# Bias products of the block choice on four 32-row groups of the array

**Profile.** The page is one execution under the profiler, slowest core; times in us unless marked ns, Lnnn a source line. Parts: engine busy times, 40 slices in busy tenths (PEclk is TensorE's granted clock), DMA queues, the critical chain, the costliest instruction groups (busy, mean ns, idle before and its releaser), DMA issues.

```text
span 2123.0 us, 42259 instructions; the slowest of 8 cores (2117.8 to 2123.0 us)
## 1 busy us (share of the span) xinstructions
PE 1956.0 (92%) x12914; PEld 946.1 (45%) x13144; DVE 1026.1 (48%) x1966; ACT 842.2 (40%) x1276; POOL 664.5 (31%) x641
## 2 busy tenths in 40 slices
PE   2778888999998999999998998899999999999997
PEld 1334444444444444444443344444444444444443
DVE  2568665342355343434566876544325534434343
ACT  2655455656454111111335654555665311111110
POOL 1475201010124444444455430010102443333334
PEclk9899999999999999999999999999999999999999
DMA  9866621010145435344541044101002421313112
GB/s 177 199 96 95 105 46 41 2 41 2 41 80 95 75 54 87 50 81 65 125 130 51 21 84 78 41 2 41 2 20 62 100 50 21 60 21 60 21 71 89
DMA packets 36942, 136.94 MB, mean 65 GB/s; under 512 B 4864, under 2 KB 4992, under 8 KB 29568
## 3 DMA queue, kind: packets, MB, share of 16 engines
q0 software_dynamic: 21936, 85.11, 25.2%
q1 hardware_dynamic: 14800, 49.13, 7.0%
HBM read 202.00 MB, written 17.32 MB: 103 GB/s over the span
## 4 chain that ended last, share of the span: by engine, by line
PE 82%; issue 5%; DVE 4%; DMA 3%; POOL 2%; ACT 2%; DVEq 0%; POOLq 0%; ACTq 0%; SPq 0%
PE PS L1032 21%; PE PS L1024 20%; PE PS L997 10%; PE PS L889 6%; PE PS L1005 5%; PE PS L1014 5%; PE PS L963 4%; PE PS L941 3%; DMA SB<-w_ada 3%; PE PS L937 2%; PE PS L909 2%; PE PS L876 1%; PE PS L895 1%; DVE SB L1312 1%; POOL SB L1468 1%
## 5 line engine op out<-in xcount | busy, mean ns | idle before, releaser
L1476 POOL TENSOR_TENSOR SB<-SB 128x512 f32<-128x512 f32 x320 | 407.1, 1273 | 1092.3 <-DVE SB L1394 998.6
L1032 PE MATMUL PS<-SB 128*128 128x512 bf16 x2005 | 478.1, 379 | 4.5 <-DVE SB L1400 1.8
L1024 PE MATMUL PS<-SB 128*128 128x512 bf16 x2000 | 478.0, 380 | 2.8
L1132 ACT ACTIVATE SB<-PS 128x512 f32<-128x512 f32 x256 | 152.5, 597 | 676.3 <-PE PS L1024 674.3
L1119 ACT ACTIVATE SB<-PS 128x1024 bf16<-128x1024 f32 (+3 forms) x382 | 329.4, 914 | 162.2 <-PE PS L941 107.5
L1400 DVE SCALAR_TENSOR_TENSOR SB<-PS,SB 128x512 bf16<-128x512 f32 x256 | 177.0, 691 | 405.6 <-ACT SB L1132 405.6
L1032 PEld LDWEIGHTS PS<-SB 128*128 128x128 bf16 x2048 | 199.9, 98 | 244.4 <-issue 4.7
L1394 DVE TENSOR_TENSOR SB<-PS,SB 128x512 f32<-128x512 f32 x320 | 220.8, 691 | 172.2 <-PE PS L1032 111.8
L1024 PEld LDWEIGHTS PS<-SB 128*128 128x128 bf16 x2048 | 196.6, 98 | 230.5 <-issue 2.4
L997 PE MATMUL PS<-SB 128*128 128x512 bf16 x1002 | 239.7, 381 | 11.4 <-ACT SB L1119 3.5
L889 PE MATMUL PS<-SB 128*128 128x512 bf16 x796 | 212.3, 389 | 6.0 <-ACT SB L1086 2.9
(11 more groups left out here) (114 smaller groups left out, 1600.3 us busy)
## 6 DMA issues: line engine op xcount, KB each, us to landing
SB<-x SPq DMA_DIRECT2D x32, 512.0 KB, 8.5
SB<-w_up POOLq DMA_DIRECT2D x16, 1024.0 KB, 10.1
SB<-w_down POOLq DMA_DIRECT2D x16, 1024.0 KB, 10.0
SB<-w_ada POOLq DMA_DIRECT2D x24, 512.0 KB, 8.8
SB<-w_ada POOLq DMA_DIRECT2D x48, 256.0 KB, 3.9
SB<-w_kvq POOLq DMA_DIRECT2D x8, 1024.0 KB, 12.0
SB<-w_gate POOLq DMA_DIRECT2D x8, 1024.0 KB, 10.8
xsp<-SB SPq DMA_DIRECT2D x16, 512.0 KB, 3.0
```

Source lines behind the costliest of these rows:

```text
L1024: ins = e.matmul(ps(it.t.b, 512), w[:, k, fc:fc + 128], h[:, k], start=k == 0, stop=k == 7)
L1032: ins = e.matmul(ps(it.t.b, 512), u[:, f, it.tq * 128:(it.tq + 1) * 128], w[:, f], start=f == 0, stop=f == 7)
L1476: e.tensor_tensor(out=xh, in0=xh, in1=yt(it.n), op=ALU.add).then_inc(sem['xadd'], 1)
```

**Timings so far.**

| what | value |
|---|---|
| time, median of 3 runs | 2126.82 us (2126.34 to 2127.61) |
| time of the profiled execution | 2124.63 us |
| its span on the slowest core (6) | 2123.0 us |
| TensorE products busy | 1956.0 us, 92% |
| VectorE busy | 1026.1 us, 48% |
| ScalarE busy | 842.2 us, 40% |
| GpSimd busy | 664.5 us, 31% |
| chain that ended last: TensorE | 82% |
| chain that ended last: L941 and L937 | 3% and 2% |

**Reference program.**

```python
MOBA_HEADS, MOBA_BLOCK, MOBA_TOPK = 8, 256, 3     # SEQ 2048, HEAD_DIM 64
gate = jnp.einsum('bhsd,bhnd->bhsn', qh, k_mean)          # k_mean: mean key of each block
gate = jnp.where(past[None, None], gate, NEG_INF)         # past: block < block of the query
_, sel = lax.top_k(gate, topk)
s_sel = jnp.einsum('bhqd,bhqtld->bhqtl', qc, kg) * scale  # scores against the chosen blocks
...
p = jax.nn.softmax(jnp.concatenate([s_sel, s_own], axis=-1), axis=-1)
```

**Modification.** The bias products of both steps of a group are issued ahead of its score products, four in a row, each on its own 32 rows of the array; before, two were issued ahead of the score products of each step, each on 64 rows. The rows of `biasq` are laid out anew for that: each 32-row part holds four heads by eight blocks, and the same values are written in both halves that need them (four writes instead of two in each ranking step). TensorE now waits for the banks of both steps before the first of the four.

```diff
-        biasq = bf(TR + 4320, 4, 2, 8, 8)
+        biasq = bf(TR + 4320, 4, 4, 4, 8)
...
                 elif it.k == 'att_qk':
                     A = QA(it.s)
                     e.wait_ge(sem['qkd'], 52 * (it.l + 1))
+                    if it.kind == 'mb' and it.steps[0]['bias']:
+                        bt = biasT[it.s % 2]
+                        if it.steps[0]['c'] == 0 and it.steps[0]['p'] == 0:
+                            e.wait_ge(sem['bt'], it.l * 2 + it.s - 1)
+                        for s_ in it.steps:
+                            need(e, s_['t'])
+                        for i, s_ in enumerate(it.steps):
+                            for hf in range(2):
+                                r0 = 64 * hf + 32 * i
+                                r = r0 + s_['p'] * 8 + s_['c'] // 2
+                                one = identb[r0:r0 + 32, r:r + 1].to_broadcast([32, 128])
+                                e.matmul(ps(s_['t'].b + hf, 512)[:, s_['q0']:512], one, bt[r0:r0 + 32, s_['q0']:512],
+                                         start=True, stop=False)
                     for s_ in it.steps:
-                        need(e, s_['t'])
+                        if it.kind == 'sw' or not s_['bias']:
+                            need(e, s_['t'])
...
-                            if s_['bias']:
-                                bt = biasT[it.s % 2]
-                                if s_['c'] == 0 and p == 0:
-                                    e.wait_ge(sem['bt'], it.l * 2 + it.s - 1)
-                                for hf in range(2):
-                                    r = hf * 64 + (2 * p + hf) * 8 + s_['c'] // 2
-                                    one = identb[hf * 64:(hf + 1) * 64, r:r + 1].to_broadcast([64, 128])
-                                    e.matmul(ps(b + hf, 512)[:, q0:512], one, bt[hf * 64:(hf + 1) * 64, q0:512], start=True,
-                                             stop=False)
...
-                    for dd in range(2):
+                    rh = rk.rearrange('p (a h f) c -> p a h f c', a=2, f=2)
+                    for dd in range(4):
                         b_ = biasq[:, 2 * t:2 * t + 2, dd]
-                        e.tensor_scalar(out=b_[:, :, :, 0:nb], in0=rk.rearrange('p (a b) c -> p a b c', a=2), scalar1=NEG,
+                        e.tensor_scalar(out=b_[:, :, :, 0:nb], in0=rh[:, :, :, dd // 2], scalar1=NEG,
                                         scalar2=None, op0=ALU.mult)
                         ins = e.memset(b_[:, :, :, nb:nb + 1], 0.0)
```

**Predicted.** The prediction took TensorE as the bound where the change acts. 68 of 96 groups saving 0.15 to 0.21 us each make 10 to 14 us, taken as 13: 2114 us, with a range of 2105 to 2122 us.

**Effect.** New time over old: 1.0035, so close to no change.

| what | before | after |
|---|---|---|
| time, median | 2126.82 us | 2133.39 us (2131.01 to 2134.61, 7 runs) |
| ratio after to before | | 1.0035, 95% interval 1.0023 to 1.0047 |
| time of the profiled execution | 2124.63 us | 2131.01 us |
| its spans, 8 cores | 2117.8 to 2123.0 us | 2124.4 to 2129.4 us |
| granted clock, medians of the dies | 0.988, 0.988 | 0.988, 0.987 |

The change made the kernel slower by 0.35%. A median here is that of all executions of a kernel, in some of which one die ran at a lower granted clock and the time was 2 to 16% longer; the ratios and their intervals leave those out. The last row is worked out from the source views of the bias and score products: from the start of the first bias product of a layer to the start of its last score product, summed over the two layers and averaged over the 8 cores (before 394.6 to 396.4 us, after 400.5 to 402.4 us).

What follows compares the result with a forecast made beforehand.

Steps and rivals of the forecast that it cites:

- That four products on 32 rows run side by side as two on 64 rows do: Bias products on TensorE: four overlap like two, saving each group one pair slot, 21 us at most over 96 groups.
- The forecast's way to a loss: Bias products run two and two: nothing saved, 0.27 us lost in 28 short groups, 2134 us; slower by over 0.2%: chance 0.07.
- That a group with its saving saves 0.15 to 0.21 us on the array: Biased attention groups on TensorE: one pair slot of 0.22 us less, 0.15 us if four products overlap less well.
- That short groups (with four filler products or none before the next group) save nothing and lose nothing: Short biased groups: bias starts at 510.62 instead of 510.35, last score pair out about when it was; no saving.
- That 68 of the 96 groups keep their saving, and the forecast 28 short ones lose nothing: Biased groups: 28 estimated short from the filler schedule; the other 68 save 10 to 14 us, taken as 13.
- That four small operations more of VectorE in each ranking step are off the path: Eight ranking steps: four small VectorE operations more in each, claimed to be off the path; no size given.

**Why the prediction was wrong.**

The forecast was 2114 us (2105 to 2122), faster by 13 us; the kernel took 2133.4 us, slower by 6.6 us (ratio 1.0035, 1.0023 to 1.0047).

The main cause is the joint wait. All four bias products of a group need the PSUM banks of both steps, which come free only with the second exponential of the group before; until then each step waited for its own. With this wait alone, and products, rows and layout as before, the kernel took 2135.7 us (ratio 1.0042, 1.0028 to 1.0056), so the wait by itself is enough for the whole loss. In the stretches where the bias is used the wait cost 8.5 us over both layers (404.0 us against 395.5), 8.4 us of it in the short groups, those with four filler products or none before the next group, and in the groups right behind them, and the rest of the change gave 2.4 us back (401.7 us).

Point by point:

- **That four products on 32 rows run side by side as two on 64 rows do: right.** Four products of 385 ns each ended 0.40 us after the first started. The forecast's way to a loss, that they would run two and two and the later start would then cost 0.27 us in 28 short groups, came to 2134 us. That this lies beside the measured time is luck: they did not run two and two, and the later start, which was real, cost more than that in fewer groups while the other groups gained.
- **That a group with its saving saves 0.15 to 0.21 us on the array: a size was off, it was 0.11 us.** The slot of one pair, 0.22 us, is saved, but going from 32-row bias products to 64-row score products costs 0.11 us: the score products started 0.33 us after the bias products instead of 0.22, and their weights were loaded 0.32 us after the bias products began instead of beside them. A long group went from 4.16 to 4.05 us. With two 32-row products per step, so several such changes of size in each group, the kernel took 2153.7 us (ratio 1.0133), with 0.32 us from pair to pair.
- **That short groups (with four filler products or none before the next group) save nothing and lose nothing: wrong, and this is the step that failed.** The argument let the four products start at the very end of the second exponential, and took it that the last score products then come out when they did. Two terms were left out there: a released product starts 0.25 to 0.29 us after the exponential ends, and the change of size costs 0.11 us. Before, in the group behind a short one, the last pair of score products started 0.47 us after that end (511.09 against 510.62); with the change it was 0.84 us (0.29 to the bias products, 0.33 for these, 0.22 for the first score pair). The wait for the release could be read in the kernel before: the exponentials ended at 510.62 us and the second step of the group started at 510.87. Until the change only one of two steps met this delay, and the other one's bias and score products, 0.44 us of array time, were done ahead of it. Now both steps stand behind it. In addition the first exponential starts 0.87 us after its group instead of 0.76, behind 0.33 us of bias instead of 0.22. A group can follow the last no sooner than after 0.87 + 1.94 + 0.25 = 3.06 us, which is what the trace shows time and again where 2.04 to 2.65 us stood before.
- **That 68 of the 96 groups keep their saving, and the forecast 28 short ones lose nothing: wrong.** A short group takes the next one with it. Eleven pairs a layer, 22 in all, went from, say, 2.43 + 3.39 = 5.82 to 3.06 + 3.19 = 6.25 us, about 0.4 us more each: 8.8 us over both layers on the mean of the cores. All other groups together saved 2.9 us there, and the sliding-window groups between them took 0.4 us more, which makes the 6.2 us by which the stretches grew.
- **That four small operations more of VectorE in each ranking step are off the path: right.** With the new layout alone the ratio was 1.0003 (0.9993 to 1.0013).

With the change only in groups behind at least eight filler products the stretches fell to 391.9 us, below the 395.5 of before. This shows from the other side that the loss sat in the short groups. The whole kernel was then no slower than before, and not measurably faster (ratio 0.9996, 0.9985 to 1.0006). Only 1.7 of those 3.6 us lay in the stripes with bias: 3.2 us were saved in the other groups and 1.5 us lost in the eleven pairs a layer, where a group with four products in front starts its exponentials 0.11 us later and the short one behind it waits for them.

What stays open: between the two stripes with bias stand four sliding-window groups that take about 15.6 us in some stretches and about 17 us in others, with the change and without it. The longer form stood in 12 of 16 stretches before, in 13 after the change, in all 16 with the wait alone and in one (in a second trace in three) with the change in long groups only. What decides between the two forms stays open, and about 2 us by which the stretches were shorter in the last case go back to it.

**What to carry to other kernels.**

Before products of two steps are issued together, look at what releases each of them: a joint issue turns two waits into one for the later, and what had been done between the two releases is then added behind the last. Price it by the shortest period that is left (group start to first evacuation, both evacuations, release), and compare this with the length of each group, the short ones apart, not with the mean. And a saving by smaller row tiles is worth the saved slot less the price of each change of the number of rows.

**What the runs showed of the hardware.**

- Four bf16 products on 32 rows each, of 512 columns, into four PSUM banks, took 0.40 us from first start to last end, where each is listed with 0.385 us.
- Products on another number of rows follow about 0.1 us later than those on the same number: 0.31 to 0.33 us instead of 0.22 behind 512 columns, from 32 to 64 rows, from 64 to 32 and from 64 to 128. The weights of the next size were loaded only then; with an equal size they were loaded beside the running products.
- From the end of ScalarE's exponential to the start of the product of TensorE that waited for it, it was 0.25 us in the kernel before and with the wait in any form 0.25 to 0.29 us.
